# Inverse roots of norms and readouts: from Sqrt on ScalarE and a reciprocal on VectorE to Ln and Exp on ScalarE

**Profile.** How to read it: one execution, slowest core, us unless ns; L and a number is a source line. 1 busy time by engine, 2 the same in 40 slices (tenths; PEclk the granted TensorE clock), 3 DMA queues, 4 the chain that set the end, 5 groups by cost and what they waited for, 6 DMA issues and landing times.

```text
span 3204.6 us, 36987 instructions
## 1 busy us (share of the span) xinstructions
PE 3013.0 (94%) x15120; PEld 2409.7 (75%) x15120; DVE 1502.1 (47%) x2181; ACT 997.5 (31%) x1631; POOL 306.6 (10%) x395
## 2 busy tenths in 40 slices
PE   6999999998799999979999899997987999989997
PEld 5867778785588888858887578884766678778886
DVE  6548352424655554255555533336555544343333
ACT  2222222222421221235554422223364443232222
POOL 2011010102400000042330200002000000000000
PEclk9999999999899999989999999998998999999999
DMA  6324211111243443112211243322221123323331
GB/s 225 112 62 142 72 56 56 33 53 40 72 139 124 120 131 99 55 48 56 57 52 47 61 134 126 98 86 66 76 66 60 61 83 97 102 80 92 99 95 64
DMA packets 82232, 271.97 MB, mean 85 GB/s; under 512 B 11407, under 2 KB 14777, under 8 KB 81408
## 3 DMA queue, kind: packets, MB, share of 16 engines
q1 hardware_dynamic: 73296, 248.55, 25.6%
q0 software_dynamic: 7280, 16.68, 1.8%
q10 hardware_dynamic: 1488, 4.38, 0.3%
HBM read 267.36 MB, written 8.95 MB: 86 GB/s over the span
## 4 chain that ended last, share of the span: by engine, by line
PE 83%; DVE 8%; ACT 5%; issue 1%; DMA 1%; POOL 1%; ACTq 0%; DVEq 0%
PE bank L574 24%; PE bank L575 24%; PE bank L577 20%; PE bank L579 3%; PE bank L687 3%; PE bank L620 2%; PE bank L765 2%; PE bank L755 1%; DVE total L1505 1%; PE bank L661 1%; PE bank L662 1%; DVE small L1750 1%; DVE x_lat_lo L1474 1%; DVE w_lo L1418 1%; ACT w_hi L957 1%
## 5 line engine op out<-in xcount | busy, mean ns | idle before, releaser
L574 PE MATMUL bank<-x_lat_hi,w_hi 128*128 128x512 f32 x2128 | 871.9, 410 | 63.9 <-DVE x_lat_lo L1474 52.2
L575 PE MATMUL bank<-x_lat_lo,w_hi 128*128 128x512 f32 x2128 | 838.7, 394 | 0.0
L1418 DVE TENSOR_TENSOR w_lo<-w_raw,w_hi 128x1024 fp32r<-128x1024 f32 (+3 forms) x410 | 479.4, 1170 | 624.0 <-ACT w_hi L957 622.8
L577 PE MATMUL bank<-x_lat_hi,w_lo 128*128 128x512 f32 x1862 | 733.9, 394 | 0.0
L957 ACT ACTIVATE w_hi<-w_raw 128x1024 fp32r<-128x1024 f32 (+3 forms) x410 | 400.9, 979 | 518.3 <-PE bank L579 454.4
L574 PEld LDWEIGHTS bank<-x_lat_hi,w_hi 128*128 128x128 f32 x2128 | 404.4, 190 | 194.7 <-issue 82.3
L575 PEld LDWEIGHTS bank<-x_lat_lo,w_hi 128*128 128x128 f32 x2128 | 405.6, 191 | 77.2 <-issue 4.3
L577 PEld LDWEIGHTS bank<-x_lat_hi,w_lo 128*128 128x128 f32 x1862 | 354.4, 190 | 77.9
L574 PE MATMUL bank<-x_ctx_hi,w_hi 128*128 128x256 f32 x864 | 257.5, 298 | 5.2 <-DVE x_ctx_lo L1474 2.8
L575 PE MATMUL bank<-x_ctx_lo,w_hi 128*128 128x256 f32 x864 | 247.4, 286 | 0.0
L1429 DVE CUSTOM_DVE_ANT_0 dot_out<-w_raw,cond 128x1024 bf16<-128x1024 f32 x176 | 219.1, 1245 | 11.1 <-DMA w_raw<-in_ada 7.5
(11 more groups left out here) (331 smaller groups left out, 4006.2 us busy)
## 6 DMA issues: line engine op xcount, KB each, us to landing
w_raw<-in_w SPq DMA_DIRECT2D x180, 512.0 KB, 3.6
w_raw<-in_ada SPq DMA_DIRECT2D x88, 512.0 KB, 4.3
w_raw<-in_in SPq DMA_DIRECT2D x62, 512.0 KB, 3.6
w_raw<-in_ret_in SPq DMA_DIRECT2D x48, 512.0 KB, 3.6
w_raw<-in_na_qkv SPq DMA_DIRECT2D x24, 512.0 KB, 3.7
w_raw<-in_w SPq DMA_DIRECT2D x24, 384.0 KB, 3.1
w_raw<-in_ret_out SPq DMA_DIRECT2D x32, 256.0 KB, 2.6
scale_w<-in_ada_scale ACTq DMA_DIRECT2D x2, 2048.0 KB, 20.1
```

The lines of the kernel that those rows point to most:

```text
L574: matmul(o, hi, x[0][:, k, :], start=k == 0, stop=False)
L575: matmul(o, hi, x[1][:, k, :], start=False, stop=False)
L577: matmul(o, lo, x[0][:, k, :], start=False, stop=False)
L1418: tensor_tensor(w_lo[:, slot, 0:n], w_raw[:, i % NRAW, 0:n], w_hi[:, slot, 0:n].bitcast(F32), ALU.subtract).then_inc(s["w_used"], 1)
```

**Old kernel.**

| | before |
|---|---|
| time, median of 3 runs (us) | 3205.38 (3204.23 to 3206.38) |
| the profiled execution: time / span (us) | 3205.85 / 3204.6 |
| mean granted TensorE clock, share of full speed | 0.974 |
| busy: PE / PEld / DVE / ACT / POOL (us) | 3013.0 / 2409.7 / 1502.1 / 997.5 / 306.6 |
| share of PE / DVE / ACT on the chain that ended last | 83% / 8% / 5% |
| of it the reciprocal of the norms, DVE total L1505 | 1% |

**Task.**

```python
def layer_norm(x, g, b):
    xf = x.astype(jnp.float32)
    xc = xf - jnp.mean(xf, -1, keepdims=True)
    var = jnp.mean(xc * xc, -1, keepdims=True)
    return (xc * lax.rsqrt(var + LN_EPS) * g.astype(jnp.float32) + b.astype(jnp.float32)).astype(x.dtype)

def rms_norm(x, g=None):
    xf = x.astype(jnp.float32)
    y = xf * lax.rsqrt(jnp.mean(xf * xf, -1, keepdims=True) + RMS_EPS)
    ...

    # retention, for each of 4 heads (512 wide), context and latent
    def readout(o, g):
        n = o.shape[2]
        y = rms_norm(o).transpose(0, 2, 1, 3).reshape(B, n, hv).astype(g.dtype)
        return (jax.nn.silu(g) * y) @ w_out
```

**Patch.** ScalarE takes Ln where it took Sqrt, waits for it, and then takes Exp with scale -0.5 in place, which gives the inverse root. VectorE's reciprocals go. Ahead of ScalarE's wait for the sum of squares stands an instruction that loads the table that holds both functions. The semaphores are renamed to match; VectorE and TensorE wait for them at the same places as before.

```diff
+LN_EXP = "natural_log_exp_and_others"
...
-                free(5, (s["root"], NORM_AT[name, g] + 1))
+                free(5, (s["variance_log"], NORM_AT[name, g] + 1))
...
-                free(6, (s["ret_root"], 2 * h + gi + 1))
+                free(6, (s["ret_log"], 2 * h + gi + 1))
...
-        def root(name, g, eps):
+        def inverse_root(name, g, eps):
+
+            at = NORM_AT[name, g] + 1
+            nc.scalar.preload_act_table_set(LN_EXP)
             A.wait_ge(s["square_summed"], SQ_BASE[name, g] + KD)
             A.wait_ge(s["constants_set"], 3)
-            activation(total[g], banks[5][:, 0:TOKENS[g]], ACT.Sqrt, bias=eps_col[eps]).then_inc(s["root"], 1)
+            activation(total[g], banks[5][:, 0:TOKENS[g]], ACT.Ln, bias=eps_col[eps]).then_inc(s["variance_log"], 1)
+            A.wait_ge(s["variance_log"], at)
+            activation(total[g], total[g], ACT.Exp, scale=-0.5).then_inc(s["inverse"], 1)
...
+                nc.scalar.preload_act_table_set(LN_EXP)
                 A.wait_ge(s["ret_squares"], 2 * h + gi + 1)
                 A.wait_ge(s["constants_set"], 3)
-                activation(sq, banks[6][:, 0:n], ACT.Sqrt, bias=eps_col[RMS_EPS], scale=D / RET_DV).then_inc(s["ret_root"], 1)
+                activation(sq, banks[6][:, 0:n], ACT.Ln, bias=eps_col[RMS_EPS], scale=D / RET_DV).then_inc(s["ret_log"], 1)
+                A.wait_ge(s["ret_log"], 2 * h + gi + 1)
+                activation(sq, sq, ACT.Exp, scale=-0.5).then_inc(s["ret_inverse"], 1)
                 yield
...
-        def inverse_root(name, g):
-            at = NORM_AT[name, g] + 1
-            V.wait_ge(s["root"], at)
-            nc.vector.reciprocal(total[g], total[g]).then_inc(s["inverse"], 1)
...
-            inverse_root(name, g)
             yield
...
         def rms_norm(name, gain, stored=False):
-            inverse_root(name, LAT)
...
-                V.wait_ge(s["ret_root"], 2 * h + gi + 1)
-                nc.vector.reciprocal(sq, sq).then_inc(s["ret_inverse"], 1)
                 yield
```

More of the change, by code:

```diff
@@ L1011, in layer_norm @@
                     yield
-            root(name, g, LN_EPS)
+            inverse_root(name, g, LN_EPS)
             yield
@@ L1029, in rms_norm @@
         def rms_norm(name):
-            root(name, LAT, RMS_EPS)
+            inverse_root(name, LAT, RMS_EPS)
             for k in range(KD):
@@ L1393, in act_program @@
         ffn(2, "final", (s["x_lo"], X_BASE["ffn", LAT] + KD))
-        root("final", LAT, RMS_EPS)
+        inverse_root("final", LAT, RMS_EPS)
     def dve_program():
```

**Effect.** The kernel now needs 1.1% less time.

The changed kernel takes 3168.46 us (median of 4 runs, 3167.61 to 3169.74), against 3204.81 us for the kernel before in the same comparison: a ratio of 0.9886, 95% interval [0.9869, 0.9903], 36.4 us faster.

The account below looks back on a forecast made before the run. TensorE was taken to set most of the time, standing idle in the norms' serial chain. Savings of 18.6 us in latent norms, plus the context norm and the readouts, summed to 26 us: 3179 us, between 3171 and 3188.

Parts of the forecast that it names:

- the last readout: Head 3's readout in retention, on the chain of waits: about 2.65 us saved for the latent tokens, about 1.2 for the context.
- the term of 2 us for the readouts of retention's heads 0 to 2: Retention's readouts of heads 0 to 2, which run between projections: they may give 2 us in all.
- The latent norms: Seven 128x512 norms where TensorE stands idle: Exp replaces the reciprocal, each saves 2.65 us, 18.6 us in all.
- The context norm of the first layer: Context norm at 848 us: its reciprocal of 1.76 us is on the chain of waits, giving about 1.3 us.
- The table load: ScalarE's load ahead of the wait in the norms: moving it ahead of the wait is worth almost nothing, at most 0.1 us.
- the forecast's strongest way to a slower kernel: Norms and retention: Ln and Exp each load a table, two further 1.28 us loads per norm, about 3212 us; slower 0.02.

**Why the prediction was wrong.**

The forecast was a gain of 26 us, 3179 us, with at best 3171; the kernel gained 36 us and took 3168.46. The terms for the norms and for the last readout came out as forecast. The step that failed is the term of 2 us for the readouts of retention's heads 0 to 2, which gave 10.4 us, and with it the view that a reciprocal hidden behind projections costs next to nothing. The main cause: VectorE's reciprocal held up work in VectorE's queue that TensorE waited for, and TensorE's clock fell to half behind that wait.

**The latent norms: right.** The forecast said that each of seven latent norms saves a reciprocal of 3.35 us and pays an Exp of about 0.7 us, 2.65 us net, 18.6 us in all. Exp took 0.63 us, and the scaling began 1.38 us after the start of the logarithm where it had begun 4.11 us after the start of the square root, 2.7 us less, 7 x 2.7 = 19 us. With the norms alone changed, those of the context included, the kernel took 3184.26 us against 3206.06 us, 21.8 us less.

**The context norm of the first layer: about right.** The forecast took 1.3 us for it, because the reciprocal of 1.76 us was on the chain that ended last. TensorE has latent work until shortly before the context's first tile is ready, so the wait for that tile was only 0.34 us; but it went on from tile to tile. From TensorE's last latent matmul to the last one of the context's first block (timeline before, then after):

```profile
851.27 0.39 PE L579 MATMUL bank<-x_lat_hi,w_lo 128*128 128x512 f32 x1
852.00 0.36 PE L574 MATMUL bank<-x_ctx_hi,w_hi 128*128 128x256 f32 x1 [0.34 <-DVE x_ctx_lo L1474]
...
859.58 0.41 PE L579 MATMUL bank<-x_ctx_hi,w_lo 128*128 128x256 f32 x1
```

```profile
831.32 0.39 PE L580 MATMUL bank<-x_lat_hi,w_lo 128*128 128x512 f32 x1
...
838.82 0.41 PE L580 MATMUL bank<-x_ctx_hi,w_lo 128*128 128x256 f32 x1
```

That is 8.3 us before and 7.5 us after, 0.8 us less. With the norms alone changed it is 7.5 us too, and in a kernel with the norms of before and unused matmuls in the readouts 8.3 us. By some 50 us behind the last latent matmul the difference to the kernel before is 1.5 us; how much of the later part is the clock's was not tried.

**The last readout: right.** For head 3, 2.65 us were forecast for the latent readout, and the stretch between its two sums of squares went from 15.99 to 13.25 us, 2.7 us. For its context readout 1.2 us were forecast, and TensorE's first product of the context, which waited for VectorE before and no longer does, went from 4.51 to 3.33 us behind the context's sum of squares (766.54 and 751.02 us), 1.2 us (timeline before, then after):

```profile
771.05 0.36 PE L574 MATMUL bank<-ret_y_hi,w_hi 128*128 128x256 f32 x1 [1.02 <-DVE ret_y_lo L1678]
```

```profile
754.35 0.28 PE L575 MATMUL bank<-ret_y_hi,w_hi 128*128 128x256 f32 x1
```

**The readouts of heads 0 to 2: this step failed.** The forecast gave them 2 us in all, because they run between projections. They gave 10.4 us: the stretch from a head's sum of squares over the latent tokens to the one over the context went from 22.26, 18.80 and 18.77 us to 16.46 us each. Two things were left out.

First, VectorE's queue. TensorE's next step in the readout needs a bank of PSUM that VectorE empties when it multiplies the context's tiles with the gate, and in VectorE's queue that stood behind the reciprocal, a weight split and the scaling of the latent tiles. VectorE stood still 2.57 us for the square root and then 3.35 us in the reciprocal, while a dot product and a weight split that needed neither lay behind (head 0). TensorE's idle time at that bank was 4.53, 2.11 and 2.11 us, and with the change it is 1.34, 1.36 and 1.36 us: 4.7 us. That VectorE's queue is the cause was shown by putting the burden back: with VectorE waiting for the logarithm and taking an unused reciprocal in these three heads, and nothing else changed, the kernel took 3178.82 us and the stretches were 22.00, 18.78 and 18.77 us again, so 10.2 of the 10.4 us were gone.

Second, TensorE's clock. Behind the idle 4.53 us in head 0 four matmuls took 2.07 us, with the change 1.13 us; in heads 1 and 2 it was the four after the next projections, 1.67 and 1.79 us against 1.02. The granted clock before was 0.50, the lower of its two levels (1.2 GHz of 2.4), from 227 to 233 us and again from 411 to 414 and from 592 to 595 us; with the change it stayed at 1.00 in these stretches of the readouts. The kernel before with 34 unused matmuls in front of this wait was faster, 3201.53 us against 3206.06 (ratio 0.9987 [0.9978, 0.9997]), and the three stretches fell by 5.7 us although the waits on VectorE ended as late as before. 4.7 us of idle time and 5.7 us of clock are the 10.4. The Trainium skill's page "TensorE: Matmul & The Clock Gate", section "What's actually happening", says that the array's clock is gated by how busy it has been, full or half; the trace agrees, with 2.07 us against 1.13 us for the same four matmuls.

**The table load: right about its place, wrong about its worth.** The forecast said that loading the table ahead of the wait is worth almost nothing, since the load of Sqrt already began when the last Square ended and was covered by the wait. That holds for the place: with the new load Ln in the mix norm began 0.1 us later behind the last Square than Sqrt had. But the instruction also chooses the table. Without it, Ln and Exp each loaded one of their own, and the kernel took 3195.25 us, a ratio of 0.9968 in place of 0.9886. The Trainium skill's page "ScalarE: Activation LUTs", section "Table sets: the hidden batching unit", lists one set with both functions; the trace agrees, with 17 loads at the roots (9 and 8) where the kernel without the instruction has 34. The same case was the forecast's strongest way to a slower kernel, 3212 us: it was too pessimistic. It counted two further loads for each norm as lost time, but only one is: the load ahead of Ln hides behind the wait for the sum, as the forecast itself had said of Sqrt's, and only the one ahead of Exp, 1.3 us, is on the path. How the 3212 us were added up the forecast does not say.

**What stays open.** The first readout was reached 2.0 us earlier in the profiled execution after. A kernel that is the same as the one before up to there reached it equally early (211.36 us), so this is spread between executions and not the change's. Most of it arose from 160 to 180 us, where the granted clock was 0.91 in the profiled execution before and 1.00 in the one after, although the program is the same up to there. How the 10.4 us divide between VectorE's wait for the root and the reciprocal itself was not tried.

**What to carry to other kernels.**

An operation on an engine with one queue is priced by what stands behind it in that queue, and by the wait in front of it too: look for what the other engines need next from that engine, up to the next wait of the bottleneck, here 12 us behind the start of the reciprocal. Where the bottleneck is TensorE, an idle stretch costs its length and can cost matmuls at half clock behind it: here it did behind 4.53 and 2.11 us and did not behind 1.34 us, and the second part was the larger, 5.7 us of 10.4. When one function becomes two on ScalarE, a table that holds both is part of the change: without it 26 of the 36 us were lost.

**What the runs showed of the hardware.**

Extra work can make a kernel faster: 34 unused matmuls in three readouts took 4.5 us off the median; in the first of these readouts, with 18 of them, the granted clock from 215 to 245 us stayed at 1.00 where it had been 0.89. An Exp of 128x512 from SBUF took 0.63 us, less than the Ln of the same size from PSUM (0.69 us) and a fifth of VectorE's reciprocal (3.35 us). A table load took 1.28 us, every time, and Sqrt or Ln could start 0.01 us behind it: in the final norm before, the last Square ended at 3186.82 us, the load began at 3186.84 and Sqrt at 3188.14, 1.3 us for the change of tables. The Trainium skill's page "ScalarE: Activation LUTs", section "What ACT_TABLE_LOAD costs", gives about 1283 ns for the load and a further 1380 ns for a drain, 2.66 us for a change of tables. The trace agrees with the load and shows no such drain; the measurement decides.
